# Issuing the weight units of z, o, the first q and the first output blocks one by one

**Profiler page.** How to read it: one execution, slowest core, us unless ns; L and a number is a source line. 1 busy time by engine, 2 the same in 40 slices (tenths; PEclk the granted TensorE clock), 3 DMA queues, 4 the chain that set the end, 5 groups by cost and what they waited for, 6 DMA issues and landing times.

```text
span 2908.3 us, 44710 instructions; the slowest of 8 cores (2889.6 to 2908.3 us)
## 1 busy us (share of the span) xinstructions
PE 2627.9 (90%) x16693; PEld 1514.5 (52%) x16693; DVE 1484.2 (51%) x1957; ACT 964.5 (33%) x1934; POOL 190.8 (7%) x307
## 2 busy tenths in 40 slices
PE   6899999998778899788778789899999999999996
PEld 5455555554355565455445545455555555566663
DVE  7563666544356656444355533366666666611114
ACT  2361346532245555333334322222222222300001
POOL 5000000000000000000000000000000000000000
PEclk8899999999889999999889999999999999999998
DMA  9373564478854433578898767534434444155445
GB/s 238 62 164 53 118 134 90 69 199 225 226 128 93 88 87 83 143 217 227 238 218 190 187 155 172 135 70 72 77 70 70 70 72 74 35 123 93 102 82 159
DMA packets 129451, 371.46 MB, mean 128 GB/s; under 512 B 33316, under 2 KB 56492, under 8 KB 117054
## 3 DMA queue, kind: packets, MB, share of 16 engines
q0 software_dynamic: 42048, 152.37, 31.5%
q1 hardware_dynamic: 76534, 197.31, 22.0%
q10 hardware_dynamic: 10656, 18.91, 2.3%
HBM read 426.43 MB, written 94.46 MB: 179 GB/s over the span
## 4 chain that ended last, share of the span: by engine, by line
PE 72%; DMA 12%; DVE 8%; issue 3%; ACT 2%; SPq 1%; DVEq 0%; ACTq 0%
PE ps L512 38%; PE ps L1063 11%; PE ps L523 10%; DVE arena L1467 5%; DMA s_ssd<-arena 4%; PE ps L782 3%; DVE arena L1470 3%; PE ps L952 2%; DMA s_C<-arena 2%; DMA arena<-vsp 1%; PE ps L621 1%; DMA arena<-st_C 1%; DMA arena<-st_ssd 1%; DMA arena<-xfull 1%; DMA hms<-arena 1%
## 5 line engine op out<-in xcount | busy, mean ns | idle before, releaser
L512 PE MATMUL ps<-arena 128*128 128x512 bf16 (+3 forms) x6816 | 1133.6, 326 | 15.4 <-ACT arena L1415 12.0
L512 PEld LDWEIGHTS ps<-arena 128*128 128x128 bf16 x6816 | 572.7, 98 | 562.7 <-issue 29.2
L1470 DVE SCALAR_TENSOR_TENSOR arena<-arena,pps 128x1184 f32<-128x1184 f32 (+4 forms) x341 | 441.0, 1304 | 232.6 <-ACT arena L1428 82.0
L1467 DVE TENSOR_TENSOR arena<-arena 114x456 bf16<-114x456 f32 (+15 forms) x407 | 388.0, 974 | 320.4 <-ACT arena L1267 113.9
L523 PE MATMUL ps<-arena 128*114 128x512 bf16 (+2 forms) x2208 | 521.1, 388 | 3.8 <-ACT halo_s L1216 2.1
L523 PEld LDWEIGHTS ps<-arena 128*114 128x114 bf16 (+2 forms) x2208 | 285.4, 132 | 189.0 <-issue 22.4
L1467 DVE TENSOR_TENSOR arena<-arena,ps 128x384 f32<-128x384 f32 (+4 forms) x185 | 158.4, 870 | 377.6 <-PE ps L1063 235.5
L2066 POOL DMA_DIRECT2D arena<-wu x290 | 153.6, 530 | 2645.3 <-PE ps L512 1066.7
L1063 PE MATMUL ps<-arena 128*128 128x384 bf16 x1980 | 321.9, 326 | 0.0
L1467 DVE TENSOR_TENSOR arena<-ps,arena 128x1026 f32<-128x1026 f32 (+8 forms) x256 | 198.3, 804 | 223.5 <-PE ps L512 72.7
L1063 PEld LDWEIGHTS ps<-arena 128*128 128x128 bf16 x1980 | 193.7, 98 | 128.0
(11 more groups left out here) (243 smaller groups left out, 2010.5 us busy)
## 6 DMA issues: line engine op xcount, KB each, us to landing
arena<-wu POOLq DMA_DIRECT2D x290, 512.0 KB, 5.8
arena<-st_ssd SPq DMA_DIRECT2D x16, 1024.0 KB, 7.6
s_ssd<-arena SPq DMA_DIRECT2D x16, 1024.0 KB, 11.3
arena<-st_C SPq DMA_DIRECT2D x16, 1024.0 KB, 8.0
s_C<-arena SPq DMA_DIRECT2D x16, 1024.0 KB, 10.2
arena<-xres SPq DMA_DIRECT2D x16, 577.0 KB, 11.1
h1s<-arena SPq DMA_DIRECT2D x16, 577.0 KB, 10.5
arena<-h1s SPq DMA_DIRECT2D x16, 577.0 KB, 5.9
```

Of the source, the lines that this page charges most:

```text
L512: m = e.matmul(bank(b0 + si)[:, 0:n], lhsT=w[:, kc * 128:kc * 128 + 128], rhs=src[:, kc, o:o + n], start=kc == 0, stop=kc == KC - 1)
L1467: return e.tensor_tensor(out=out, in0=a, in1=b, op=op).then_inc(s_dve, dve(*ev))
L1470: return e.scalar_tensor_tensor(out=out, in0=a, scalar=s, in1=b, op0=op0, op1=op1).then_inc(s_dve, dve(*ev))
```

**Old kernel.**

- runs: 2913.16, 2905.82 and 3165.13 us, median 2913.16 us
- the profiled execution's own time, its span: 2909.86 us, 2908.3 us
- spans of the 8 cores: 2889.6 to 2908.3 us
- TensorE matmul busy: 2627.9 us (90% of the span)
- z stage with state steps, 600 to 800 us: PE busy 162.41 of 200 us, granted clock 0.90, DMA share 0.86
- q, k, v stages, 800 to 1205 us: PE busy 359.63 of 405 us, clock 0.98, DMA share 0.41
- o stage with state steps, 1205 to 1455 us: PE busy 193.68 of 250 us, clock 0.91, DMA share 0.84
- first output blocks, 1455 to 1700 us: PE busy 190.14 of 245 us, clock 0.93, DMA share 0.78
- s_ssd stores, st_ssd loads: median to landing: 11.3 us, 7.6 us
- s_C stores, st_C loads: median to landing: 10.2 us, 8.0 us
- weight units: median to landing, all; in z; in o: 5.8 us; 14.9 us; 13.9 us
- first issue of each bunch of four in z and o: 618.11, 673.54, 730.20, 793.54; 1204.20, 1265.61, 1320.86, 1375.51 us

**Task.**

```python
u = rmsnorm(h, norm1_w) @ w_in
z, xBC, dt_raw, q, k, v, i_raw, f_raw, o_raw = split(u)
...
y_ssd, S = ssd_scan(xs, dt, A, Bm, Cm, S, L)            # 32 heads of 64, state 128
h_ml, C, n, m = mlstm_scan(q, k, v, ig, lf, C, n, m, L)  # 8 heads, state 128 x 256
y_ssd = rmsnorm((y_ssd + D * xs) * silu(z), ssd_norm_w)
y_ml = sigmoid(o_raw) * rmsnorm(h_ml, ml_norm_w)
h = h + concatenate([y_ssd, y_ml]) @ w_out
up = causal_dwconv(rmsnorm(h, norm2_w) @ w_up)
gate, val = split(up)
h = h + (silu(gate) * val) @ w_down
```

**Patch.** In GpSimd's program the issue of a unit gets a further wait, for a count of TensorE's. Of every group of four the first unit is issued as before, and the next three after tiles 1, 3 and 5 of the group in work. That holds for z from unit 8, o from unit 4, the q units 1 to 3 (in the last z group) and the output units 1 to 3 (in the last o group); output units 5 to 7 wait for output blocks 0, 1 and 2.

```diff
--- before.py
+++ after.py
@@ -2063,6 +2063,14 @@
                 if PREV[name] is not None:
                     e.wait_ge(s_pe, at["w_used", PREV[name]])
+                kind, u = name
+                j = u % 4
+                if j and (kind == "z" and u >= 8 or kind == "o" and u >= 4):
+                    e.wait_ge(s_pe, at[kind, 10 * (u // 4 - 1) + 2 * j - 1])
+                elif j and (kind == "q" or kind == "p") and u < 4:
+                    e.wait_ge(s_pe, at["z" if kind == "q" else "o", 29 + 2 * j])
+                elif j and kind == "p" and u < 8:
+                    e.wait_ge(s_pe, at["p1", 3 * j - 1])
                 e.dma_start(out=ring[s], in_=wu[src]).then_inc(s_w[s], n_w[s]("w", name))
```

**Effect.** Run time stayed within half a per cent, down by 0.26%.

The kernel with the change takes 2903.95 us (median) against 2911.22 us of the kernel before: a ratio of 0.9974, 95% interval 0.9963 to 0.9984. So it is faster by 0.26%, some 7.6 us, where 24 us were forecast. The profiled execution took 2913.7 us, on core 6; the mean of the eight cores' spans fell from 2900.7 to 2892.0 us.

What follows compares the result with a forecast made beforehand. It took the limit in z and o to alternate: state store and load just after four units go out together, TensorE between bunches. Terms 13 + 3 + 4 + 8 - 3 = 25 us gained, rounded to 24: 2889 us, range 2868 to 2908.

Steps and rivals of the forecast that it cites:

- In o, half to two thirds of the 23.5 us lost behind three bunches, 13 us: o stage: of 23.5 us TensorE time lost behind three bunches of weight units, spreading them regains 13 us.
- In z a quarter of TensorE's waits for the state, 8 us: z stage: TensorE waits 23.5 + 11.9 us for the state; spreading the units gains a quarter, 8 us.
- The strongest way to no gain is that the DMA engines are the limit over whole stages: Whole stages (engines 0.86 and 0.84 busy): spread units only slow later stores; new p7 to p10 bunch costs 5 us: 2918 us.
- 3 us at the start of o: Start of o, behind the p_ssd store and chunk loads: about 1.3 MB less there could give 5 us, 3 taken.
- 4 us at the start of the first output stage: Start of the first output stage: the ogs store of 15.16 us, at the page's usual length, becomes 4 us shorter.
- Output units 7 to 10 come out together and cost 3 us: Output stage: units p7 to p10 come out together when output block 2 is done, losing 3 us.

**Why the prediction was wrong.**

The main cause of the measured outcome. The change makes the kernel 7.6 us faster (ratio 0.9974), and as far as the runs can tell it comes from the six weight units that no longer go out just before the o stage and just before the first output stage. At each of these two starts TensorE waits once for a short chain of transfers: a store must land (the prompts' SSD state, or the last of the o tiles' output) before SyncE's program may issue the reads of the next chunk's q, k and v. Before the change four weight units (2 MB) went out together just ahead of that store (on core 2 from 1204.20 us, the store at 1207.48, and from 1433.38 us, the store at 1438.01). With three of them held back the store at the start of o landed in 5.7 us and not 13.9, and that at the start of the output stage in 6.8 us and not 15.8 (means of the eight cores). With these six units held back alone the kernel took 2906.03 us against 2912.98, ratio 0.9969, and TensorE's waits for the chunk reads fell from 44.6 to 34.3 us per core, as with the whole change. With only the other 18 units spread, the ratio was 0.9997 (0.9982 to 1.0012), which leaves room for 5 us at most.

Point by point:

- "In o, half to two thirds of the 23.5 us lost behind three bunches, 13 us": this failed, and it is the main miss. From o tile 3 to tile 39 the stage took 201.7 us before and 200.7 after. The step took the stalls behind the bunches as the price of the bunching. They were the price of the bytes: with the units left out of the transfers, so that their projections used old weights, this stretch took 180.5 us and the z and o stages fell by 22.6 and 29.5 us, 2.5 us for each unit of 524 KB. That is 210 GB/s, about the rate at which these stages move data anyway: 228 and 227 GB/s before, 230 in both with the units spread, 231 and 227 with them left out. The state loads and stores and the weights share engines that are 0.84 to 0.91 busy, and a state store of 18.47 us still ended last with the units spread, against one of 17.89 before: what a unit no longer costs one store it costs a later one. With the middle units alone spread, TensorE's wait for one part of the state step fell from 11.0 to 6.7 us and that for the other rose from 20.6 to 28.2.
- "In z a quarter of TensorE's waits for the state, 8 us": failed for the same reason. z took 206.3 us before and 205.1 after, with a standard error of 1 to 2 us, and q and k 215.2 and 216.2. The prediction had read that the chain in z is nearly all DMA between the bunches too, which fits a stage bound by bytes, and still booked a gain.
- "The strongest way to no gain is that the DMA engines are the limit over whole stages", so that spread units slow later stores by what they spare the first: this was right of the stages' middles and wrong of the whole, since the starts gained.
- "3 us at the start of o": near; the stretch from tile 0 to tile 3 took 25.6 us before, 21.7 after, 3.9 less. The number hides two larger ones. The store became 8.2 us shorter and the read of the chunk's v behind it 4.0 us longer (8.2 to 12.2), since the first unit held back goes out after o tile 1, just ahead of that read. With the units left out the read took 8.3 us and the stretch 17.4.
- "4 us at the start of the first output stage", the last store of the o tiles back at the usual length of a store on the page: the mechanism was right, the size too small by half. The first output block fell from 32.3 to 23.2 us, 9.1 us. All of it is that one store, which went from 15.8 to 6.8 us on the mean of the cores (15.16 to 7.10 on core 2); the read of v behind it hardly changed (5.60 and 5.09 us on core 2). The estimate took it down only to some 11 us, about the median of the state stores, which run in the full stages.
- "Output units 7 to 10 come out together and cost 3 us": the mechanism was right, the size again under half. The sixth output block rose from 13.9 to 20.9 us. When output units 5 to 7 were released one tile apart, with the z and middle o units in bunches as before, that block went back to 13.9 us. The stage took 241.7 us against 247.2 with the bunch, but on another chip, and the whole time shows no gain from it (ratio 0.9968 against 0.9969).

The forecast was 13 + 3 + 4 + 8 - 3 = 25 us; what the stages show, in the same order, is about 1 + 4 + 9 + 1 - 7 = 8 us, with the first and fourth terms within scatter. So 21 us of the forecast were booked where no gain can be measured, and the two terms that were too small (4 for 9, 3 for 7) nearly cancelled each other, which is luck.

The Trainium skill says in "DMA: Bandwidth & Descriptors", section "Issuing engines are not separate DMA queues", that transfers started by ScalarE, SyncE and GpSimd run on the same 16 DMA engines and interleave. The runs agree: GpSimd's weight units and SyncE's state stores are in different queues, and yet each unit taken out of the z or o stage gave 2.5 us back, and a store of ScalarE's fell from 15.8 to 6.8 us with three of GpSimd's units held back.

**What to carry to other kernels.**

Before moving a prefetch, ask whether the stage is bound by bytes or by one late transfer. A sign of the first in this kernel: the DMA engines are 0.84 to 0.91 busy over the whole stage, stores of the same stream end last again and again, and the rate is the same (some 230 GB/s) whatever the order. There moving a transfer within the stage moved the stall with it, and leaving its bytes out gained. Moving bytes out of such a stage into a slacker one (the DMA share was 0.41 in q, k and v) should gain too, but no run here tried it. Where TensorE stands once for a short chain of transfers, as at a stage's start, holding back what nobody needs yet gained that time. The release point matters: here a unit let out between the store and the read behind it gave 4 of the 8 us back; a release behind the whole chain was not tried. And in an in-order issue queue look at what queues up behind the last held unit, for it comes out as a new bunch.

**What was not expected of the hardware.**

- SyncE's own issue instructions grew long at times when much was in flight: two issues of a chunk's loads took 7.17 and 5.50 us on core 2 after the new bunch, where the medians of these lines are 2.13 and 0.88 us. They stand in the chain beside the 7.16 us of the transfer. It takes no bunch of weights: in the kernel before the second line has an issue of 5.46 us too (median 0.86). What makes an issue long, no run isolates.
- A weight unit's price in the full stages, 2.5 us, is the same in z and o (22.6 / 9 and 29.5 / 12), although the state steps and the stores beside them differ; the rate of the whole stage is the same in both, too (228 and 227 GB/s before).
